# Block layer on eight cores: the rows after the first norm turned by transposes, and earlier splits of weight chunks

## The diff under test

At the root the products with x_own and with the diagonal go; TensorE turns `x1` by eight transposes, four behind each half that VectorE has added. XN0's and DQ0's high parts move ahead on ScalarE and DQ0's low part ahead of the sums of gates on GpSimd. Each step of `cum_sums` waits for its own source. WO0's low part moves ahead on GpSimd, WO3's moves from VectorE to GpSimd, one rotation of keys moves ahead, VectorE splits one more feed-forward chunk ahead of the root, and two feed-forward chunks are loaded earlier.

```diff
-for _n in ("IQ", "KG", "WO3"):
+for _n in ("IQ", "KG"):
     LOW_ON[_n] = "V"
...
@@ sync
             sp.dma_start(w_fpost[:], t_in["w_fpost"].to_broadcast([P, D])).then_inc(q["fpost_in"], 16)
+            load(CHUNKS[FF_FIRST + 1])
             sp.wait_ge(q["gv_ready"], 1)
             load("WO3")
             sp.wait_ge(q["s_ready"], 1)
             load(CHUNKS[FF_FIRST + 2])
-            load(CHUNKS[FF_FIRST + 1])
+            load(CHUNKS[FF_FIRST + 3])
             sp.wait_ge(q["o_t_ready"], 1)
             load(CHUNKS[FF_FIRST + 6])
-            for i in (3, 4, 5, 7):
+            for i in (4, 5, 7):
                 load(CHUNKS[FF_FIRST + i])
@@ tensor, cum_sums
-                    pe.wait_ge(q["later_ready"], min(i, 1) + 1)
+                    if i == 0:
+                        pe.wait_ge(q["g_ready"], 2)
+                    else:
+                        pe.wait_ge(q["later_ready"], min(i, 2))
@@ tensor, behind mix(3)
-            pe.wait_ge(q["late_in"], 32)
             for k in range(KT):
-                pe.matmul(ps[:, X1_BANKS[k // 2], (k % 2) * P:(k % 2 + 1) * P], x_own[:, k * P:(k + 1) * P], ident,
-                          start=(k % 2 == 0), stop=False, skip_group_check=True)
-            pe.wait_ge(q["diag_ready"], 1)
-            for k in range(KT):
-                m = pe.matmul(ps[:, X1_BANKS[k // 2], (k % 2) * P:(k % 2 + 1) * P],
-                              relu_h[:, k // 4, (k % 4) * P:(k % 4 + 1) * P], rstd_diag[:], start=False, stop=(k % 2 == 1),
-                              skip_group_check=True)
+                if k % 4 == 0:
+                    pe.wait_ge(q["x1_ready"], k // 4 + 1)
+                m = pe.transpose(ps[:, X1_BANKS[k // 2], (k % 2) * P:(k % 2 + 1) * P], x1[:, k * P:(k + 1) * P], ident)
                 if k % 2:
                     m.then_inc(q["x1t_ready"], 1)
@@ scalar
                 dsa_keys(p)
+            act.wait_ge(q["ku_ready"], NB)
+            high("XN0")
             act.wait_ge(q["u_nat"], 2)
...
-            high("XN0")
+            high("DQ0")
...
             gate_ln(1)
-            high("DQ0")
             high("XN1")
@@ gpsimd
             low("XN0")
+            low("DQ0")
...
-            low("DQ0")
+            low("XN1")
             weigh(6)
             weigh(5)
-            low("XN1")
             weigh(4)
             low("DQ1")
             weigh(3)
             weigh(2)
             low("XN2")
+            rotate_keys(4)
             weigh(1)
...
             low("XN3")
             weigh(0)
-            rotate_keys(4)
             rotate_keys(0)
+            low("WO0")
...
-            low("WO0")
             low("WO1")
             low("WO2")
+            low("WO3")
@@ vector
             mix_low(1, 6)
-            low("WO3")
...
-            low_upto(FF_FIRST + 1)
+            low_upto(FF_FIRST + 2)
...
             dve.wait_ge(q["out_rstd"], 1)
-            dve.tensor_scalar(rstd_diag[:], ident, stat[:, 2:3], None, ALU.mult).then_inc(q["diag_ready"], 1)
```

More of the change, by code:

```diff
@@ L211, in block_program @@
         (dq_n, q_lo) = region("dq_hold", HALF, [("dq_n", [P, HALF])], [("q_lo", [P, 4, P], F32R)])
-        (dq_rot, q_hi, rstd_diag) = region("q_hold", HALF, [("dq_rot", [P, 4, P])], [("q_hi", [P, 4, P], F32R)],
-                                           [("rstd_diag", [P, P])])
+        (dq_rot, q_hi) = region("q_hold", HALF, [("dq_rot", [P, 4, P])], [("q_hi", [P, 4, P], F32R)])
         (sq_d, iq_s, g_parts, own_gla) = region("own_hold", S, [("sq_d", [P, S])],
@@ L262, in block_program @@
             attn_evac attn_masked o_ready o_sq o_rstd o_done o_t_ready mix_hi_done mix_lo_done
-            mask_ready logit_ready masked exp_done p_norm pt_ready prob_hi_done prob_lo_done v_hi_done v_lo_done pv_ready out_half out_ready out_sq out_rstd diag_ready x1_ready
+            mask_ready logit_ready masked exp_done p_norm pt_ready prob_hi_done prob_lo_done v_hi_done v_lo_done pv_ready out_half out_ready out_sq out_rstd x1_ready
             x1_sq x1_rstd x1t_ready x1t_hi_done x1t_lo_done f1_ready relu_done square_done ht_ready ht_hi_done
```

## The computation

```python
h = rmsnorm(x, norm_mix_pre[l])
proj = h @ w_in[l]                       # g_q g_k g_v g_lr g_r d_q d_k d_v i_q i_k i_w
...
mixed = jnp.concatenate([gla_out, dsa_out], axis=-1) @ w_out[l]
x = x + rmsnorm(mixed, norm_mix_post[l])          # the root between the two halves of the layer
hf = rmsnorm(x, norm_ffn_pre[l]) @ w_ff1[l]
ff = jnp.square(jax.nn.relu(hf)) @ w_ff2[l]
x = x + rmsnorm(ff, norm_ffn_post[l])
```

## The kernel as it stood

| | before |
|---|---|
| median of 3 runs | 274.57 us (273.17 to 275.63) |
| profiled execution, its time | 273.77 us |
| its span (slowest core, all cores) | 272.0 us (269.6 to 272.0) |
| TensorE matmuls busy | 253.1 us (93%) |
| VectorE busy | 215.9 us (79%) |
| ScalarE busy | 179.4 us (66%) |
| GpSimd busy | 82.4 us (30%) |
| granted TensorE clock, mean by core | 0.994 to 0.999 |

### Its profile

One profiled execution on the slowest core, in us unless ns is written; L12 is line 12 of the kernel. 1 busy time (PEld: TensorE's weight loads), 2 busy tenths in 40 slices (PEclk: granted clock), 3 DMA queues, 4 the chain that ended last, 5 costly groups with the idle time before them and its releaser, 6 DMA issues.

```text
span 272.0 us, 3669 instructions; the slowest of 8 cores (269.6 to 272.0 us)
## 1 busy us (share of the span) xinstructions
PE 253.1 (93%) x1396; PEld 216.5 (80%) x1396; DVE 215.9 (79%) x294; ACT 179.4 (66%) x240; POOL 82.4 (30%) x71
## 2 busy tenths in 40 slices
PE   0799999999899999999999999999999998999891
PEld 0799999989799999755778788888888886878680
DVE  1369989969999999999594787999986778777833
ACT  3689835979284443177669587969876776877811
POOL 0000012733869789993517950000000000000000
PEclk9999999999999999999999999999999999999997
DMA  6999864122056475998404495979999999999002
GB/s 158 281 335 330 295 239 190 49 75 83 0 138 229 176 248 218 313 313 301 155 0 155 167 311 188 294 296 286 331 336 325 357 336 352 340 351 341 29 1 78
DMA packets 10015, 61.21 MB, mean 225 GB/s; under 512 B 1114, under 2 KB 1548, under 8 KB 3468
## 3 DMA queue, kind: packets, MB, share of 16 engines
q1 hardware_dynamic: 9996, 60.97, 67.5%
HBM read 60.44 MB, written 0.52 MB: 224 GB/s over the span
## 4 chain that ended last, share of the span: by engine, by line
PE 49%; DMA 18%; DVE 18%; ACT 10%; issue 2%; POOL 1%; DVEq 0%; SPq 0%; ACTq 0%; POOLq 0%
DMA raw<-in_F_6b 11%; PE ps L397 9%; PE ps L399 9%; PE ps L398 8%; DVE ring_lo L1291 6%; DMA raw<-in_F_3b 5%; PE ps L419 5%; PE ps L442 4%; PE ps L444 4%; ACT ring_hi L831 3%; PE ps L451 3%; DMA raw<-in_XT 2%; PE ps L550 2%; DVE prob L1455 2%; DVE scores L1409 2%
## 5 line engine op out<-in xcount | busy, mean ns | idle before, releaser
L831 ACT CAST ring_hi<-raw 128x2048 fp32r<-128x2048 f32 x29 | 55.1, 1910 | 15.1 <-DMA raw<-in_XN 3.4
L1291 DVE TENSOR_TENSOR ring_lo<-raw,ring_hi 128x2048 fp32r<-128x2048 f32 x21 | 47.7, 2288 | 9.5 <-ACT ring_hi L831 9.5
L1423 DVE TENSOR_SCALAR_CACHE_REDUCE junk<-scores,key 128x1024 bf16<-128x1024 f32 x32 | 40.9, 1279 | 1.1
L1163 POOL TENSOR_TENSOR ring_lo<-raw,ring_hi 128x2048 fp32r<-128x2048 f32 x8 | 36.8, 4615 | 1.2 <-DVE ik_d L1381 1.2
L1291 DVE TENSOR_TENSOR more_lo<-raw,more_hi 128x2048 fp32r<-128x2048 f32 x12 | 27.2, 2287 | 4.4 <-ACT more_hi L831 4.4
L442 PE MATMUL ps<-ring_hi,xt_hi 128*128 128x340 f32 x64 | 21.5, 340 | 8.7 <-ACT xt_hi L839 8.7
L831 ACT CAST more_hi<-raw 128x2048 fp32r<-128x2048 f32 x12 | 22.6, 1910 | 3.8 <-DMA raw<-in_F_5b 2.1
L397 PE MATMUL ps<-ring_hi,xt_hi 128*128 128x256 f32 (+1 forms) x80 | 23.9, 299 | 0.0
L399 PE MATMUL ps<-ring_hi,xt_lo 128*128 128x256 f32 (+1 forms) x80 | 23.5, 293 | 0.0
L398 PE MATMUL ps<-ring_lo,xt_hi 128*128 128x256 f32 (+1 forms) x80 | 23.5, 293 | 0.0
L444 PE MATMUL ps<-ring_lo,xt_hi 128*128 128x340 f32 x64 | 21.2, 336 | 0.0
(11 more groups left out here) (284 smaller groups left out, 661.0 us busy)
## 6 DMA issues: line engine op xcount, KB each, us to landing
raw<-in_XN SPq DMA_DIRECT2D x3, 1024.0 KB, 6.1
raw<-in_WO SPq DMA_DIRECT2D x3, 1024.0 KB, 7.1
raw<-in_XT SPq DMA_DIRECT2D x2, 1024.0 KB, 15.0
raw<-in_DQ SPq DMA_DIRECT2D x2, 1024.0 KB, 6.1
w_gr<-in_GR SPq DMA_DIRECT2D x2, 1024.0 KB, 8.4
w_gv<-in_GV SPq DMA_DIRECT2D x2, 1024.0 KB, 9.2
raw<-in_F_0a SPq DMA_DIRECT2D x2, 1024.0 KB, 11.8
raw<-in_F_0b SPq DMA_DIRECT2D x2, 1024.0 KB, 6.4
```

What stands on the lines that cost most here:

```text
L831: act.copy(split_of(n)[0], raw_of(n)).then_inc(q["w_hi"], 1)
L1163: pool.tensor_tensor(lo, raw_of(n), hi.bitcast(F32), ALU.subtract).then_inc(q["low_g"], 1)
L1291: dve.tensor_tensor(lo, raw_of(n), hi.bitcast(F32), ALU.subtract).then_inc(q["low_v"], 1)
L1423: link(dve.tensor_scalar(junk[:], scores[:], thr, None, ALU.is_ge, ALU.add, accum_out=count[:]))
```

## A guess before measuring

TensorE was taken to bound the kernel nearly everywhere, its matmuls busy 253.1 of 272.0 us. The terms summed as 274.57 - 0.7 - 0.1 - 1.0 + 0.1, about 272.9 us, range 270.8 to 274.9.

## On the chip

The edit cost 1.7% of the run time.

The changed kernel is slower: ratio of its runs to those of the kernel before 1.0168 (95% interval 1.0128 to 1.0208), which is 4.6 us on 274.5. The range of 270.8 to 274.9 us does not hold it.

What follows compares the result with a forecast made beforehand.

Steps and rivals of the forecast that it cites:

- the other moves: XN0, DQ0, WO0 and the rotation, on GpSimd and ScalarE: no TensorE wait there; XN0's high part may cost 0.1 us.
- The sums of gates: At cum_sums: the first step needs only the gates, its products cover the last sum on GpSimd; 0.7 us gained.
- The strongest way to the other side: Around the GLA products: GpSimd, with WO0's or WO3's low part, holds up TensorE by one operation; about 277.5 us.
- The root: Turning x1: dropping x_own's products gives nothing, ScalarE's high parts hide the earlier turn; 0 to 0.3 us gained, 0.1 taken.
- The feed-forward part: TensorE's 2.0 us of waits for ht_lo, behind low parts on VectorE: half expected to go, 1.0 us gained.

## Looking back

### Why the prediction was wrong

The forecast was 272.9 us, with 65% on a change within 1%; measured were 279.8 us, a ratio of 1.0168.

**The step that failed** is the one on the other moves: XN0, DQ0, WO0 and the rotation act on GpSimd and ScalarE, where TensorE shows no wait, so they were priced at nothing, but for 0.1 us for XN0's high part ahead of the gate parts. (That 0.1 was right: the turn of the gate parts starts 0.23 us behind the product before it, where it was 0.12.) GpSimd was idle from 57 to 66 us in the kernel before, and I took that for free time. It was not: VectorE works there on operands in SBUF, and a low part that GpSimd has begun holds it up. DQ0's low part, moved there, ran until 61.47 us and stretched VectorE's first score product from 0.73 to 4.63 us. ScalarE waited for the buffer that this product reads, and TensorE, two links down the chain, for ScalarE: it idled 2.6 us and then, on five of eight cores, ran for some 3.5 us at half its clock. Together the sums of gates began 4.8 us later, 3.3 us by the hold and 1.5 us by the clock. **This is the main cause of the measured time**: with DQ0's and XN1's low parts alone put back on GpSimd, the ratio was 0.998 (0.9951 to 1.001), and with nothing but a second computation of XN0's low part on GpSimd added to the kernel before, it was 1.0147 (1.0092 to 1.0202). The Trainium skill, "SBUF — State Buffer", section "Who interferes with whom", says that VectorE's second pair of SBUF ports is GpSimd's only one, taken for a whole instruction, and that VectorE needs it for two SBUF inputs or for a `tensor_scalar` in a 2-port mode. The traces agree that both forms are held: 4.63 us for the `tensor_scalar`, 4.1 us more for the one with two inputs; in which mode the first ran they do not show. VectorE's operations with an input in PSUM took their usual 0.69 us in the middle of GpSimd's low part.

The trace of the kernel before had the sign. WO3's low part took VectorE 3.96 us from 158.16 us on, where others of its size took 2.29. GpSimd was in the last of three low parts of its own when it began, and ended it at 159.97 us (slowest core, core 7):

```profile
146.23 13.74 POOL L1163 TENSOR_TENSOR ring_lo<-raw,ring_hi 128x2048 fp32r<-128x2048 f32 x3
```

VectorE's ended 2.15 us behind that. I used the 3.96 only as a cost to remove, and did not ask why it was not 2.29.

**The sums of gates**, 0.7 us by their own waits: right. The stretch from their start to the product with GQ fell from 33.56 to 32.57 us, 1.0 us. But it was not kept. The rotation moved ahead of the last two weighings on GpSimd made TensorE wait for ak_lo, 0.3 us in the median, and 1.1 us once DQ0's low part was back in its place. With the old root and the rotation in its old place as well, that wait went and one of 1.1 to 1.8 us for own_gla came, behind WO0's low part. The strongest way to the other side, named ahead, was one low part on GpSimd holding up TensorE, WO0's or WO3's, with 277.5 us. WO0's did that only in this last experiment; in the changed kernel the hold that mattered was DQ0's, on VectorE. That 277.5 lies nearer to the measured time is luck.

**The root**, 0.1 us gained: the chain up to the first feed-forward product was read rightly, since ScalarE's cast of a chunk ends when x1t_hi can begin, and that product came 4.49 us behind the last output product in both. The sentence that dropping the products with x_own "gives nothing" left out what they did: they kept TensorE busy. Without them it idled 2.4 us, the granted clock fell to 0.50 (1.2 in place of 2.4 GHz) on six of eight cores, and the next stretch took 9.57 us in place of 8.30. With x_own's products kept as mere filling ahead of the transposes, clock and stretch were back (1.00, 8.29 us). The Trainium skill, "TensorE: Matmul & The Clock Gate", section "What's actually happening", has the clock set by how busy the array has been, with these two levels; the traces agree on the levels, 0.50 and 1.00, but behind the same idle stretch some cores fell and some did not. In the time of the slowest core this is not resolved: the root's change alone gave 0.9988 (0.9957 to 1.0019), and putting the root back beside the low parts moved the ratio from 0.998 to 0.9965, with intervals that overlap. In the mean span of the eight cores it is: putting the root back there took 1.0 us off (standard error 0.2), while the new root alone in the kernel before added nothing (272.4 us against 272.6).

**The feed-forward part**, 1.0 us gained by shorter waits for ht_lo: right in kind, and in size partly by luck. That part took 83.48 us in place of 84.32, nearly alike on all cores (83.43 to 83.61). The forecast halved the 2.0 us of one core; the other seven had waited 0.2 to 0.9 us, and what was left on any core was 0.4 us at most, so nearly all went and not half. Which of its edits did it (the earlier loads, WO3's low part on GpSimd, one chunk more ahead of the root) was not tried apart.

Without the moved low parts of DQ0 and XN1 and without the new root, the change is a small gain: 0.9965 (0.9941 to 0.9988).

### What to carry to other kernels

Before an operation moves to a stretch where GpSimd is idle, look at what VectorE does there: if it reads two tensors from SBUF, or runs a `tensor_scalar` from SBUF to SBUF, and TensorE waits for it two links down, the slot is not free. An operation of one size that takes two times in one profile is a sign of such a hold; ask what the other engine had begun.

Products that look like waste in a wait can be what keeps TensorE's clock. Count such an idle stretch as itself plus what half clock costs behind it: here 0.6 to 1.6 us on the cores where the clock fell behind one of 2.35 us, nothing on the others. Whether the whole time shows it differed from kernel to kernel here: 1.0 us beside the other moves, nothing with the new root alone.

### What the runs showed of the hardware

- A low part on GpSimd that began first holds VectorE's operation to its own end: 4.63 us for one of 0.48 us (`tensor_scalar`, SBUF to SBUF; 0.73 us where GpSimd ended 0.45 us behind its start), and three with two SBUF inputs took 6.58 us, not 2.46. In the profile the held operation counts as busy from its start.
- TensorE's clock fell to half behind idle stretches of 2.35 to 3.0 us, but not on every core: on five of eight behind 2.6 us, on six of eight behind 2.9 to 3.0 us, and at the root, behind 2.35 us, on six (the changed kernel, and the new root alone) or seven (the low parts put back). The same stretch left the others at full speed. Where it fell, it mostly fell after work had begun again, up to 2 us after (64.4 and 177.1 us on core 3 of the changed kernel, with work from 62.5 and 175.1 us on); with the low parts put back it fell on one core 0.3 us before the end of the idle stretch at the root and on another at its end. Behind 0.6 us at the root it fell on no core.
